# Normalising attention outputs: VectorE copies and takes the reciprocal in place of ScalarE's logarithm and exponential

**Profile.** How to read it: one execution, slowest core, us unless ns; L and a number is a source line. 1 busy time by engine, 2 the same in 40 slices (tenths; PEclk the granted TensorE clock), 3 DMA queues, 4 the chain that set the end, 5 groups by cost and what they waited for, 6 DMA issues and landing times. The chain is left out here.

```text
span 3463.1 us, 50468 instructions; the slowest of 8 cores (3423.8 to 3463.1 us)
## 1 busy us (share of the span) xinstructions
PE 2928.8 (85%) x16874; PEld 1396.8 (40%) x17136; DVE 1105.7 (32%) x2008; ACT 1776.9 (51%) x2654; POOL 453.9 (13%) x390
## 2 busy tenths in 40 slices
PE   5779797887887889866759999999179999999998
PEld 2323232232233333211114444444146666666665
DVE  3444334133143424111102333433213333434342
ACT  2358698898747789678742333332113232333332
POOL 1101010000010000000012333443201010101011
PEclk9999899999998999867879999999679999999999
DMA  8624131122153211000048222222781110101000
GB/s 163 112 69 66 55 53 31 45 41 58 32 95 67 53 40 22 13 7 1 13 89 173 79 80 79 80 79 74 151 134 38 38 50 26 50 25 50 26 38 25
DMA packets 96901, 209.31 MB, mean 60 GB/s; under 512 B 5520, under 2 KB 41488, under 8 KB 94608
## 3 DMA queue, kind: packets, MB, share of 16 engines
q0 software_dynamic: 45344, 74.95, 14.7%
q1 hardware_dynamic: 51312, 131.11, 11.6%
HBM read 226.46 MB, written 54.53 MB: 81 GB/s over the span
## 5 line engine op out<-in xcount | busy, mean ns | idle before, releaser
L1228 PE MATMUL ps<-t_h2T,t_wup 128*128 128x256 bf16 x4096 | 532.8, 276 | 46.5 <-DMA t_wdn<-wdn 46.5
L1298 ACT ACTIVATE t_rl<-ps 128x256 bf16<-128x256 f32 x512 | 195.3, 384 | 661.5 <-PE ps L1228 645.9
L1249 PE MATMUL ps<-t_wdn,t_uT 128*128 128x512 bf16 x1936 | 502.0, 381 | 5.9
L1228 PEld LDWEIGHTS ps<-t_h2T,t_wup 128*128 128x128 bf16 x4096 | 403.8, 99 | 191.0 <-issue 51.3
L1354 DVE TENSOR_TENSOR t_uT<-t_rl 128x256 bf16<-128x256 bf16 x512 | 210.3, 417 | 643.1 <-ACT t_rl L1298 613.7
L1007 PE MATMUL ps<-t_hTc,t_wg 128*128 128x512 bf16 x1503 | 361.2, 380 | 38.4 <-DMA t_og<-oscr 36.7
L621 ACT ACTIVATE t_aT<-ps 128x1024 bf16<-128x1024 f32 (+1 forms) x352 | 313.5, 903 | 107.5 <-PE ps L427 55.1
L639 ACT ACTIVATE t_ef<-ps 128x1024 f32<-128x1024 f32 (+2 forms) x320 | 286.2, 894 | 114.1 <-PE ps L417 103.0
L1042 ACT ACTIVATE t_gt<-ps,t_cols 128x512 f32<-128x512 f32 x192 | 132.0, 687 | 407.5 <-PE ps L1007 407.4
L619 ACT ACTIVATE t_aT<-ps 128x1024 bf16<-128x1024 f32 (+2 forms) x320 | 286.8, 896 | 87.2 <-PE ps L477 84.5
L314 PE MATMUL ps<-t_hT,t_wch 128*128 128x512 bf16 (+1 forms) x1180 | 294.9, 385 | 30.1 <-DMA t_wch<-w 8.0
(11 more groups left out here) (133 smaller groups left out, 3198.3 us busy)
## 6 DMA issues: line engine op xcount, KB each, us to landing
t_wch<-w POOLq DMA_DIRECT2D x144, 256.0 KB, 4.1
t_rx<-x SPq DMA_DIRECT2D x8, 2048.0 KB, 14.2
out<-t_rx SPq DMA_DIRECT2D x8, 2048.0 KB, 10.1
t_x<-out SPq DMA_DIRECT2D x16, 1024.0 KB, 5.0
out<-t_x SPq DMA_DIRECT2D x16, 1024.0 KB, 4.0
t_og<-oscr SPq DMA_DIRECT2D x8, 1536.0 KB, 18.4
t_xs<-x SPq DMA_DIRECT2D x16, 512.0 KB, 5.7
t_ef<-x SPq DMA_DIRECT2D x16, 512.0 KB, 5.5
```

What stands on the lines that cost most here:

```text
L1228: m = e.matmul(ps[:, 4 + slot, 0:UT], wup[:, k, f * 128:(f + 1) * 128], h2T[n % 2][:, k, :], start=k == 0, stop=k == 7)
L1249: m = e.matmul(ps[:, z, :], uT[j % NU_T][:, tb * 128:(tb + 1) * 128], wdn[:, f, half * 512:(half + 1) * 512], start=f == 0, stop=f == NF - 1)
L1298: e.activation(out=rl[i % 3][:], in_=ps[:, 4 + slot, 0:UT], func=AF.Relu).then_inc(ub.free[slot], 1)
```

**Starting point.**

| | before |
|---|---|
| time, median of 3 | 3465.65 us (3463.22 to 3469.04) |
| the profiled execution | 3464.7 us, its slowest core's span 3463.1 us |
| spans of the 8 cores | 3423.8 to 3463.1 us |
| PE busy | 2928.8 us (85%) |
| ACT busy | 1776.9 us (51%) |
| DVE busy | 1105.7 us (32%) |
| L610 and L612, the two passes of `norm` | 64 each, 597 and 629 ns (medians) |
| L827, DVE's multiplication | 64, 691 to 692 ns (medians) |
| granted TensorE clock, mean of the core | 0.932 |

**Computes.**

```python
p = jax.nn.softmax(sc, axis=-1).astype(v.dtype)          # latent (MLA) and memory attention
outs.append(jnp.einsum('bhqk,bkhd->bqhd', p, vb))
...
h = rms_norm(x, ln_mix_pre[l])                           # 16 x 2048 tokens, 1024 wide
o_mla = causal_softmax_attention(q_full, k_full, v_mla, (MLA_NOPE + MLA_ROPE) ** -0.5)   # 8 heads of 64
o_sb  = stick_breaking_attention(sq, sk, sv, SB_DIM ** -0.5)                             # 8 heads of 64
o_mem = memory_cross_attention(q_m, mem_k, mem_v, MEM_DIM ** -0.5)                       # 4 heads, 256 memory tokens
# then: each branch projected, gated, summed, projected, normed, added; then the squared-ReLU MLP
```

**Patch.** ACT's `norm` is gone. DVE's `output` now copies the output bank and the sum bank into two SBUF buffers (`oc` and `nrm`, one of each) in the step of the closing unit itself. One step later, ahead of the copies of the next unit, `normed` takes the reciprocal of the sums in place and multiplies. The stores of the memory and latent outputs wait on the new semaphore `s_om` of the multiplication.

```diff
--- before.py
+++ after.py
@@ -181,7 +181,8 @@
     ef = slots("ef", [128, 2, TG], F32, 2)
     aT = slots("aT", [128, 2, TG], BF16, 3)
     scr = sbuf(es, "scr", [128, 4, 1024], BF16)
-    nrm = slots("nrm", [128, TG], F32, 2)
+    nrm = sbuf(es, "nrm", [128, TG], F32)
+    oc = sbuf(es, "oc", [128, TG], F32)
     cq, ckv = cqkv[:, 0:3, :], cqkv[:, 3:5, :]
 
 
@@ -206,7 +207,7 @@
 
     s_z, s_a, s_av = (sem(nc, c["sems"], n) for n in ("s_z", "s_a", "s_av"))
     s_e, s_l, s_cum, s_ls = (sem(nc, c["sems"], n) for n in ("s_e", "s_l", "s_cum", "s_ls"))
-    s_nr = sem(nc, c["sems"], "s_nr")
+    s_nr, s_om = sem(nc, c["sems"], "s_nr"), sem(nc, c["sems"], "s_om")
     s_of = [sem(nc, c["sems"], "s_of%d" % i) for i in range(2)]
 
     U = [u for n in range(NQ) for u in units_of(n)]
@@ -234,7 +235,6 @@
             cnt[0] += 1
             cnt[1] += 1
         of1.append(tuple(cnt))
-    norm_units = [i for i, u in enumerate(U) if u[0] != "sb" and u[6]]
     after_sb = [first[(n, "mem")] for n in range(NQ)]
     after = [first.get((n + 1, "unit"), NU) for n in range(NQ)]
 
@@ -602,15 +602,6 @@
                 if n + 2 < NQ:
                     yield from prepare(("x", n + 2), place(n), n)
 
-            def norm(i):
-                k = nm0[i]
-                e.wait_ge(s_av, i + 1)
-                if k >= 2:
-                    e.wait_ge(s_of[0], of1[norm_units[k - 2]][0])
-                e.activation(out=nrm[k % 2][:], in_=ps[:, 5, :], func=AF.Ln).then_inc(s_of[1], 1)
-                e.wait_ge(s_of[1], of1[i][1])
-                e.activation(out=nrm[k % 2][:], in_=nrm[k % 2][:], func=AF.Exp, scale=-1.0).then_inc(s_nr, 1)
-
             def last_exp(i):
                 kind, n, hp, kb, c0, _, _ = U[i]
                 z = ps[:, 2 * (i % 2):2 * (i % 2) + 2, c0:TG]
@@ -649,8 +640,6 @@
                     work = Weave(side(n))
                 if i >= 0:
                     last_exp(i)
-                if i >= 1 and U[i - 1][0] != "sb" and U[i - 1][6]:
-                    norm(i - 1)
                 if i + 2 == after[n]:
                     work.flush()
                 if 0 <= i + 1 < NU and U[i + 1][0] == "sb":
@@ -659,7 +648,6 @@
                     first_exp(i + 2)
                 if i >= 0:
                     work.run(lambda need: by_step[i - 1] >= need[1] if need[0] == "fill" else i - after_sb[n] >= need[1])
-            norm(NU - 1)
 
         @block.vector
         def _(e):
@@ -818,13 +806,22 @@
 
             def output(i):
                 kind, n, hp, _, _, _, _ = U[i]
+                e.wait_ge(s_av, i + 1)
                 if kind == "sb":
-                    e.wait_ge(s_av, i + 1)
                     e.tensor_copy(out=sbq[n % 2][:, hp, :], in_=ps[:, 4 + hp % 2, :]).then_inc(s_of[hp % 2], 1)
                 else:
-                    e.wait_ge(s_nr, nm0[i] + 1)
-                    out = qm[n % 2] if kind == "mem" else qn[n % 2]
-                    e.tensor_tensor(out=out[:, hp, :], in0=ps[:, 4, :], in1=nrm[nm0[i] % 2][:], op=ALU.mult).then_inc(s_of[0], 1)
+                    wait(e, s_om, nm0[i])
+                    e.tensor_copy(out=oc[:], in_=ps[:, 4, :]).then_inc(s_of[0], 1)
+                    e.tensor_copy(out=nrm[:], in_=ps[:, 5, :]).then_inc(s_of[1], 1)
+
+            def normed(i):
+                kind, n, hp, _, _, _, _ = U[i]
+                out = qm[n % 2] if kind == "mem" else qn[n % 2]
+                e.wait_ge(s_of[0], of1[i][0])
+                e.wait_ge(s_of[1], of1[i][1])
+                e.reciprocal(out=nrm[:], in_=nrm[:]).then_inc(s_nr, 1)
+                e.wait_ge(s_nr, nm0[i] + 1)
+                e.tensor_tensor(out=out[:, hp, :], in0=oc[:], in1=nrm[:], op=ALU.mult).then_inc(s_om, 1)
 
             e.wait_ge(c["s_cols"], 16)
             Weave(prepare(0, 0, -1)).flush()
@@ -835,8 +832,8 @@
                 if i == first[(n, "unit")]:
                     work = Weave(side(n))
                 if i >= 1 and U[i - 1][0] != "sb" and U[i - 1][6]:
-                    output(i - 1)
-                if i >= 0 and U[i][0] == "sb" and U[i][6]:
+                    normed(i - 1)
+                if i >= 0 and U[i][6]:
                     output(i)
                 if i + 2 == after[n]:
                     work.flush()
@@ -844,7 +841,7 @@
                     added(i + 1)
                 if i >= 0:
                     work.run(lambda need: by_step[i - need[2]] >= need[1] if need[0] == "fill" else i - after_sb[n] >= need[1])
-            output(NU - 1)
+            normed(NU - 1)
 
         @block.gpsimd
         def _(e):
@@ -906,8 +903,11 @@
 
             def store(kind, n, base, src):
                 i = [u for u in range(NU) if U[u][0] == kind and U[u][1] == n][-1]
-                for o in range(2):
-                    e.wait_ge(s_of[o], of1[i][o])
+                if kind == "sb":
+                    for o in range(2):
+                        e.wait_ge(s_of[o], of1[i][o])
+                else:
+                    e.wait_ge(s_om, nm0[i] + 1)
                 e.dma_start(out=d["O"][n // NG, base:base + 4, :, (n % NG) * TG:(n % NG + 1) * TG].rearrange("c p t -> p c t"),
                             in_=src[:]).then_inc(s_ost[kind], 16)
```

**Predicted.** It took a chain, not an engine, to bound the kernel: TensorE waiting for output banks when heads close. Terms -39 - 32 + 23 + 14 = -34 us gave 3432 us, range 3375 to 3480.

**Outcome.** Run time went up by 0.54%.

The changed kernel takes 3487.7 us (median of 5, and the run that was profiled) against 3465.5 before (median of 5): a ratio of 1.0054, 95% interval 1.0036 to 1.0072, so it is slower by half a per cent. In two of the five runs one die ran at a lower clock (3599.8 and 3705.5 us), and such runs are left out of every ratio and range in this document; the other three took 3481.0, 3483.4 and 3487.7. The profiled execution has its slowest core, core 6 as before, at a span of 3486.1 us.

The account below looks back on a forecast made before the run.

Parts of the forecast that it names:

- the gain in the latent heads: At latent head closings: -39 us from shorter TensorE idle times and -32 us from slow matmul stretches gone.
- The reciprocal taken as eight passes, 3.4 us: DVE's added reciprocal over 128x512 float32: bounds 0.43 us (one pass) and 3.4 us (eight passes), the long one likelier (0.8).
- Memory heads at 5.5 us a unit, +23 us in their stages: DVE sets the memory unit, 5.5 us against about 4.1, three times in 8 stages: +34, less 11, +23 us.
- a shorter way to the first latent unit: From the memory heads to the first latent unit: 11 us saved, taken off the memory units' +34.
- Latent heads, -39 us for shorter idle times: At each of 32 latent heads TensorE's idle time falls from 1.92 to about 0.7 us: -39 us.
- Latent heads, -32 us for the clock: Half of the slow value matmul stretches after latent head closings (0.61 us for 0.39) go, 2 us each: -32 us.
- 16 stretches at 2 us each: Half of the slow matmul stretches behind 32 latent head closings counted as gone, 2 us each: -32 us.
- Stage changes to stick-breaking, +14 us: At 7 stage changes 4.1 us of DVE work stand ahead of stick sums and evictions, 2 us each: +14 us.
- the two banks: At latent head closings TensorE's next value matmuls wait for the two output banks, idle 1.92 us.
- the stick-breaking term: At 7 stage changes DVE work delays the stick sums and evictions, 2 us each: +14 us.
- the memory term: In 8 memory stages, units slowed by DVE's reciprocal, +34 us, less 11 before the first latent unit: +23 us.

**Why the prediction was wrong.**

The forecast was 3432 us, 34 below the kernel before; the kernel takes 3487.7, 22 above. The cause of the measured loss is the reciprocal: 3.35 us each, placed in DVE's queue ahead of the two copies that free TensorE's output banks. With a pass of 0.43 us put in its place and nothing else altered (so that the outputs are not divided by their sums), the kernel took 3360.9 us, 3% below the kernel before. With only the memory heads put back to their old form it took 3439.0 us (0.9912 of the kernel before, 0.9885 to 0.9940). No run kept the full reciprocal and moved it behind the next unit's copies, so it is not shown that another place would have been enough.

The step that failed is the gain in the latent heads, forecast at -71 us (-39 for shorter idle times, -32 for the clock) and measured at -10.9. On the profiled core, inside the latent stages:

| latent stages, us | forecast | measured |
|---|---|---|
| waits where a head gives way to the next | -39 | -26.1 |
| TensorE's busy time, which the clock sets | -32 | -0.4 |
| transposes waiting for DVE's row scaling | none | +15.4 |

- **The reciprocal taken as eight passes, 3.4 us: right.** It takes 3352 ns for 128x512 float32 in SBUF, and the pass of one multiplication on the same tile 427 ns, 7.85 times less. The Trainium skill, "VectorE: DVE Perf Modes", section "First, the fixed hardware budget", says the reciprocal is an iterated divide with a repeat count of 8. If each repeat costs one pass, the trace agrees.
- **Memory heads at 5.5 us a unit, +23 us in their stages: right, the sum in part by luck.** Measured 5.65 us a unit (one of the last group 5.99), and the eight stages went from 131.2 to 157.4 us, +26.2. The forecast had 34 us for the units, less 11 for a shorter way to the first latent unit. The waits ahead of that unit hardly changed (23.0 and 22.7 us in all); those inside the memory heads grew by 20.7 us and TensorE's busy time there by 5.7, so the two errors cancelled.
- **Latent heads, -39 us for shorter idle times: too large.** The idle time between two heads fell from 1.92 us to 1.01, not to 0.7. Of the 24 changes from one latent head to the next, 22 fell by 0.9 us each. The other two, in the first and fifth groups, grew by 4.8 us together, since there the copies stand behind the angle computations and the last memory head's reciprocal (4.77 and 4.18 us of idle time, before 2.03 and 2.10). That makes -15.8. After the last head of a group it is the first value matmul of stick-breaking that waits; those seven waits fell from 10.8 us to 0.5, -10.3. The forecast counted 32 changes at 1.2 us.
- **Latent heads, -32 us for the clock: wrong, and the largest miss.** The mean granted clock of the latent stages was 0.91 before and 0.90 after, and TensorE was busy 394.4 and 393.9 us. The forecast took 16 stretches at 2 us each; matmuls of 0.61 us for 0.39 over 4 us make only 1.4. The slow stretches behind the head changes did go in the last three groups (0.90, 0.92, 0.93 to 0.97, 0.97, 0.98). The clock fell in two others (0.88 to 0.85, 0.93 to 0.89), stayed in one, and fell in the first and fifth, which have the shortest heads (0.92 to 0.76, 0.76 to 0.68), where new and longer waits stood.
- **What was left out: the work woven into DVE's queue.** A reciprocal also stands ahead of the row scaling of the group after next. TensorE's transposes waited 16.4 us for it, all of it inside six of the latent stages, before 1.0. That took back what the changes from one latent head to the next had gained. With the 0.43 us pass this wait was 4.2 us. With the memory heads put back it was 7.7, nearly all in the first and fifth groups, where a latent head's own reciprocal stands ahead of the scaling.
- **Stage changes to stick-breaking, +14 us: the wait was right.** The wait for the stick sums grew by 12.2 us (4.0 to 16.2). On the profiled core TensorE was also busy 11.6 us less in these stages, so that they took only 2.2 us more; that core is the extreme, and the mean of the eight is +9.9.
- **Which engine TensorE waited for between latent heads: misread.** The forecast said, the two banks. The trace of the kernel before named ACT's exponential of the scores as what ended most of that wait (45.4 us, DVE's multiplication 10.4), since it stood behind the logarithm and exponential of the sums in ACT's order. It gave the same sign here. A kernel that freed the banks early and left both passes on ACT, behind the copies, took 3497.4 us, with 508 us in the latent stages: early banks bring nothing there as long as ACT reaches the next exponentials late.

Against the forecast, the latent heads gave 60 us less, the stick-breaking term 12 us back, the memory term took 3 more, and some 5 us of the result lie outside the attention phase (17.5 of the 22): together the 56 us between forecast and result.

How the waits and the clock go together is seen in the second group of the changed kernel. DVE, in its latent stage, and what TensorE waits for:

```profile
398.05 3.34 DVE L822 RECIPROCAL t_nrm<-t_nrm 128x512 f32<-128x512 f32 x1
401.50 0.69 DVE L824 TENSOR_TENSOR t_qm<-t_oc,t_nrm 128x512 bf16<-128x512 f32 x1
402.11 1.41 DVE L664 TENSOR_SCALAR t_scr<-t_xs,t_rstd 128x1024 bf16<-128x1024 f32 x2
403.43 1.41 DVE L664 TENSOR_SCALAR t_scr<-t_ef,t_rstd 128x1024 bf16<-128x1024 f32 x2
...
405.09 1.01 PE L378 MATMUL ps<-t_cmat,t_scr 128*128 128x128 bf16 x8 [2.67 <-DVE t_scr L664]
```

The 8 us behind this wait (us, busy time by engine, and the granted clock third from the end):

```profile
405.67:413.67 8.00, 7.25 (x41) 2.04 (x38) 6.74 (x8) 6.20 (x6) 0.00 (x0) 0.50 0.01 3
```

The same place in the sixth group, the wait and the 8 us behind it:

```profile
1248.91 0.61 PE L378 MATMUL ps<-t_cmat,t_scr 128*128 128x128 bf16 x8 [3.03 <-DVE t_scr L664]
```

```profile
1249.49:1257.49 8.00, 6.50 (x61) 2.42 (x60) 7.65 (x10) 7.33 (x8) 0.00 (x0) 1.00 0.00 0
```

A wait of 2.67 us is followed by 8 us at the lower of the clock's two levels (1.2 for 2.4 GHz), and one of 3.03 us by 8 us at the higher. So these runs show what the reciprocals of the memory heads cost in the latent stages behind them (458.4 us, and 427.6 without them: 12 us of idle and 18 us of busy time), and not a rule for which wait loses the clock; that stays open.

In the memory stages the clock did fall. The first row is the memory stage of the second group before, the second the same stage after:

```profile
361.23:377.52 16.29, 6.14 (x31) 1.83 (x30) 7.40 (x14) 12.54 (x19) 0.00 (x0) 0.99 0.29 97
```

```profile
374.01:393.67 19.66, 8.68 (x32) 2.08 (x31) 18.29 (x17) 7.48 (x11) 0.00 (x0) 0.66 0.26 80
```

TensorE is busy 8.68 us for what took 6.14: it has the lower level for most of the stage. DVE is busy 18.29 of 19.66 us, which is what bounds the stage. All eight memory stages are at 0.66 to 0.74 after; before, four were at 0.88 to 1.00 and four at 0.61 to 0.71. A slow memory stage does not by itself make the latent stage behind it slow. With the memory heads put back, the memory and the latent stage of the second group were at 0.61 and 0.96:

```profile
362.52:380.45 17.93, 9.76 (x31) 2.17 (x30) 7.40 (x14) 11.64 (x18) 0.00 (x0) 0.61 0.28 88
380.45:423.06 42.61, 37.34 (x322) 12.53 (x322) 23.11 (x26) 31.08 (x43) 0.00 (x0) 0.96 0.10 38
```

**What to carry to other kernels.**

Cost a slow operation by what stands behind it in its engine's queue, not by that engine's busy share. DVE was busy for only 40% of the span here, and the change still lost, because the copies that free TensorE's banks came after 3.35 us of reciprocal. Where every unit closes a head, as in the memory heads, the reciprocal sets the pace; where heads are long (many units between two closings) most of it hides. Changing only the latent heads gave 0.9% here. List everything that the slow operation stands ahead of, the work for later groups too: the transposes' wait of 16 us took back what the changes between latent heads gained. And set a gain forecast from the clock against the new waits of the same stages: here the clock of the latent stages did not rise as a whole (0.91 and 0.90).

**What the runs showed of the hardware.**

- A DVE reciprocal over 128x512 float32 takes 3352 ns, a logarithm and an exponential of the same size on ACT 597 and 629 ns, 1.23 us together. The Trainium skill, "ScalarE: Activation LUTs", section "What it computes", advises VectorE for the reciprocal because of the accuracy of ScalarE's own `Reciprocal`; no run here shows that function, and in time the two passes on ACT are 2.7 times shorter.
- The two copies of a 128x512 bank out of PSUM into float32 took 692 and 680 ns, the one into bf16 692 (medians).
- TensorE's busy time for one latent stage of the same matmuls was 41.29 us at a mean granted clock of 0.85 and 36.05 at 1.00. With the 0.43 us pass in place of the reciprocal all latent stages together lost 13 us of idle time (64.4 to 51.4) and 27 us of busy time (393.9 to 366.9): the clock gave back more than the waits themselves.
